# First head pair prepared inside the projection's last chunk, mask constants loaded there, second pair's values copied between the third and fourth pooled group

**Profile.** The page is one execution under the profiler, slowest core; times in us unless marked ns, Lnnn a source line. Parts: engine busy times, 40 slices in busy tenths (PEclk is TensorE's granted clock), DMA queues, the critical chain, the costliest instruction groups (busy, mean ns, idle before and its releaser), DMA issues. The chain is left out here.

```text
span 1426.1 us, 18630 instructions
## 1 busy us (share of the span) xinstructions
PE 1348.5 (95%) x6666; PEld 1102.3 (77%) x6666; DVE 831.4 (58%) x947; ACT 732.8 (51%) x820; POOL 334.8 (23%) x171
## 2 busy tenths in 40 slices
PE   8999999999799998999999799999999999999995
PEld 5778888888688887687888478887777777777773
DVE  4401111610166554655345688888888888888883
ACT  5312111222176665312343577777777777777772
POOL 0200000000183000000000423354454444555421
PEclk9999999999899999999999899999999999999997
DMA  5221111221210001343531899999999999999992
GB/s 223 83 102 67 54 49 44 89 102 52 88 41 31 1 0 28 115 148 106 183 138 74 314 340 368 371 365 358 361 369 372 369 369 365 368 356 358 362 326 60
DMA packets 74109, 284.18 MB, mean 199 GB/s; under 512 B 17489, under 2 KB 18897, under 8 KB 49489
## 3 DMA queue, kind: packets, MB, share of 16 engines
q1 hardware_dynamic: 59088, 256.31, 48.9%
q0 software_dynamic: 9216, 16.81, 4.7%
q10 hardware_dynamic: 5760, 10.49, 1.9%
HBM read 264.67 MB, written 35.65 MB: 211 GB/s over the span
## 5 line engine op out<-in xcount | busy, mean ns | idle before, releaser
L1510 DVE TENSOR_TENSOR moe_w_lo<-raw,moe_w_hi 128x2048 fp32r<-128x2048 f32 x192 | 436.2, 2291 | 74.1 <-ACT moe_w_hi L1506 74.1
L1506 ACT CAST moe_w_hi<-raw 128x2048 fp32r<-128x2048 f32 x192 | 359.3, 1909 | 70.0 <-DMA raw<-in_w_exp_gate_dram 49.8
L166 DVE TENSOR_TENSOR w_in_lo<-w_in_raw,w_in_hi 128x1024 f32 (+1 forms) x26 | 31.9, 1225 | 229.2 <-ACT w_in_hi L156 227.9
L106 PE MATMUL proj_acc_ps<-w_in_hi,h_hi 128*128 x384 | 149.6, 389 | 0.0
L107 PE MATMUL proj_acc_ps<-w_in_hi,h_lo 128*128 x384 | 149.4, 389 | 0.0
L108 PE MATMUL proj_acc_ps<-w_in_lo,h_hi 128*128 x384 | 149.4, 389 | 0.0
L1480 POOL DMA_INDIRECT out_dram<-moe_y,moe_out_row_of x32 | 61.1, 1909 | 202.0 <-ACT moe_y L1577 202.0
L106 PE MATMUL moe_gate_ps<-moe_w_hi,moe_xt_hi 128*128 128x512 f32 x256 | 105.1, 410 | 3.2 <-DVE moe_gate_rows L1787 2.2
L106 PE MATMUL moe_y_ps<-moe_w_hi,moe_ht_hi 128*128 128x512 f32 x256 | 101.8, 398 | 2.1 <-DVE moe_ht_lo L1557 2.1
L106 PE MATMUL moe_up_ps<-moe_w_hi,moe_xt_hi 128*128 128x512 f32 x256 | 103.6, 405 | 0.0
L108 PE MATMUL moe_y_ps<-moe_w_lo,moe_ht_hi 128*128 128x512 f32 x256 | 101.5, 396 | 0.0
(11 more groups left out here) (263 smaller groups left out, 2671.7 us busy)
## 6 DMA issues: line engine op xcount, KB each, us to landing
raw<-in_w_exp_gate_dram SPq DMA_DIRECT2D x64, 1024.0 KB, 13.4
raw<-in_w_exp_up_dram SPq DMA_DIRECT2D x64, 1024.0 KB, 13.4
raw<-in_w_exp_down_dram SPq DMA_DIRECT2D x64, 1024.0 KB, 11.9
w_in_raw<-in_w_in_dram SPq DMA_DIRECT2D x30, 512.0 KB, 3.4
merge_gate<-gates_scratch SPq DMA_DIRECT2D x32, 256.0 KB, 3.3
gates_scratch<-proj_staged ACTq DMA_DIRECT2D x24, 256.0 KB, 2.4
norm_x<-in_x_dram SPq DMA_DIRECT2D x8, 512.0 KB, 10.8
out_x<-in_x_dram SPq DMA_DIRECT2D x8, 512.0 KB, 5.8
```

The source lines that it names most:

```text
L106: nc.tensor.matmul(out, a_hi, b_hi, start=first, stop=False)
L166: eng.tensor_tensor(self.lo[:, c % 2, q * self.SL:(q + 1) * self.SL, :], self.raw[:, q % 2] if raw is None else raw, self.hi[:, c % 2, q * ...
L1506: self.nc.scalar.copy(self.w_hi[:, h, :], self.raw[:, h, :]).then_inc(self.w_hi_done[h], 1)
L1510: eng.tensor_tensor(self.w_lo[:, h, :], self.raw[:, h, :], self.w_hi[:, h, :].bitcast(F32), ALU.subtract).then_inc(self.w_lo_done[h], 1)
```

**Old kernel.**

| | before |
|---|---|
| time, median of 3 runs | 1428.82 us (1425.62 to 1431.52) |
| profiled execution: its time, its span | 1427.95 us, 1426.1 us |
| TensorE busy | 1348.5 us, 95% of the span |
| VectorE, ScalarE, GpSimd busy | 831.4 us, 732.8 us, 334.8 us |
| TensorE busy from 379.70 to 394.50 us, granted clock | 6.63 of 14.80 us, 0.65 |
| TensorE busy from 394.50 to 436.00 us (first pair), granted clock | 39.10 of 41.50 us, 0.96 |
| TensorE busy from 436.00 to 477.00 us (second pair), granted clock | 37.52 of 41.00 us, 1.00 |
| load of the exponential's table on ScalarE at 395.05 us | 1.28 us |

**Computes.**

```python
h = _rmsnorm(x, norm1_g[layer])
proj = h @ w_in[layer]
q, k, v, u, gate_a, gate_p = jnp.split(proj, splits, axis=-1)
q = _rmsnorm(q.reshape(b_, s_, N_HEADS, HEAD_DIM), q_norm_g[layer])
k = _rmsnorm(k.reshape(b_, s_, N_HEADS, HEAD_DIM), k_norm_g[layer])
...
attn = _dilated_attention(q, k, v).transpose(0, 2, 1, 3).reshape(b_, s_, ATTN_WIDTH).astype(x.dtype)
y_a = attn @ w_attn_out[layer]
y_p = _pool_mixer(u, w_pool_mix[layer], pool_scale[layer]) @ w_pool_out[layer]
merged = jax.nn.sigmoid(gate_a) * y_a + jax.nn.sigmoid(gate_p) * y_p
x = x + merged @ w_o[layer]
h2 = _rmsnorm(x, norm2_g[layer])
x = x + _hier_moe(h2, ...)
```

**Change tried.**

`qk_st`, `q_split`, `k_hi`, `k_lo`, `masked` and `prob` get fixed places over buffers that the last chunk of `project` no longer uses. The identity, the mask's table and the norm weights are loaded after the last weights of the projection. In chunk 6, VectorE scales the first pair's q and k, TensorE turns them ahead of the tiles 2 and 5, ScalarE and VectorE split them. `project` no longer ends with a wait for its stores; `attend` does. The sums of squares are taken in 8 steps of half the size, since `sq` is half as large. In `attend`, the load of u is issued first, GpSimd blanks only the 16 padding columns, ScalarE makes one small exponential at the start, and the second pair's values are copied between the third and the fourth pooled group. The pairs' helpers become methods of `HeadPair`. The diff, cut to its core:

```diff
+class HeadPair:
+
...
+        with nc.sbuf_tensor("pair_below", [P, below // 4], F32, side="left"), ExitStack() as place:
+            t = Scope(nc, place, "pair")
+            self.q_split = t.sb("q_split", [P, 2, S], F32R)
+            self.k_hi = t.sb("k_hi", [P, 2, S], F32R)
+            self.k_lo = t.sb("k_lo", [P, 2, S], F32R)
+            self.masked = t.sb("masked", [P, 2, S])
+            self.prob = t.sb("prob", [P, 2, S])
+            self.qk_st = t.sb("qk_st", [P, 2, TT, 2, 2, HD])
...
+    def open(self, ctx, soft):
+        nc, m = self.nc, Scope(self.nc, ctx, "pair")
+        right = [ctx.enter_context(nc.sbuf_tensor(f"pair_{n}", [P, k], F32, side="right"))
+                 for n, k in (("ident", P), ("norm_g", 2), ("scale_g", 2), ("staged", 2 * NW), ("log_held", S))]
+        self.ident, self.norm_g, self.scale_g, _, self.log_held = right
+        self.staged = right[3][:].rearrange("p (b n) -> p b n", b=2)
+        self.id_loaded, self.g_loaded, self.log_loaded = m.sem("id_loaded"), m.sem("g_loaded"), m.sem("log_loaded")
+        self.g_scaled, self.qk_staged = m.sem("g_scaled"), m.sem("qk_staged")
+        self.qk_turned, self.qk_hi_done, self.qk_lo_done = m.sem("qk_turned"), m.sem("qk_hi_done"), m.sem("qk_lo_done")
+        self.stored = soft.sems("pair_stored", 2)
+
+    def load(self, sp, consts, q_norm_g, k_norm_g):
+        sp.dma_start(self.ident[:], consts[:, C_ID:C_ID + P]).then_inc(self.id_loaded, 16)
+        sp.dma_start(self.log_held[:], consts[:, C_LOG:C_LOG + S]).then_inc(self.log_loaded, 16)
+        for i, g in enumerate((q_norm_g, k_norm_g)):
+            for a in range(2):
+                sp.dma_start(self.norm_g[a * HD:(a + 1) * HD, i:i + 1], g[0].unsqueeze(1)).then_inc(self.g_loaded, 16)
+
+    def scale_norms(self, dve):
+        dve.wait_ge(self.g_loaded, 64)
+        self.nc.vector.tensor_scalar(self.scale_g[:, 0:1], self.norm_g[:, 0:1], HD ** -0.5, None, ALU.mult
+                                     ).then_inc(self.g_scaled, 1)
+        self.nc.vector.tensor_copy(self.scale_g[:, 1:2], self.norm_g[:, 1:2]).then_inc(self.g_scaled, 1)
+
+    def stage_qk(self, dve, qkv, rqk, hp, s, twice):
+        wait(dve, self.qk_turned, hp * 8)
+        self.nc.vector.tensor_tensor(
+            self.qk_st[:, s, :, :, twice],
+            qkv[:, s, :, bass.ds(hp * P, P)].rearrange("p t (a e) -> p t a e", a=2),
+            rqk[:, s, :, bass.ds(hp * 2, 2)].unsqueeze(3).to_broadcast([P, TT, 2, HD]),
+            ALU.mult).then_inc(self.qk_staged, 1)
+
+    def turn_qk(self, pe, score, hp, a, s):
+
+        pe.wait_ge(self.qk_staged, hp * 4 + s * 2 + 2)
+        for t in range(TT):
+            half = t // (TT // 2)
+            if a and t % (TT // 2) == 0:
+                pe.wait_ge(self.qk_lo_done, hp * 8 + s * 2 + half + 1)
+            last = self.nc.tensor.transpose(score[s][:, t * P:(t + 1) * P],
+                                            self.qk_st[:, s, t, a].rearrange("p two e -> p (two e)"), self.ident[:])
+            if t % (TT // 2) == TT // 2 - 1:
+                last.then_inc(self.qk_turned, 1)
+
+    def qk_upper(self, act, score, hp, a, s):
+        for half in range(2):
+            cols = slice(half * NW, (half + 1) * NW)
+            act.wait_ge(self.qk_turned, hp * 8 + a * 4 + s * 2 + half + 1)
+            self.nc.scalar.activation((self.q_split, self.k_hi)[s][:, a, cols], score[s][:, cols], ACT.Copy,
+                                      scale=self.scale_g[:, s:s + 1]).then_inc(self.qk_hi_done, 1)
+
+    def qk_lower(self, dve, score, hp, a, s):
+
+        low = slice(HD, P) if s == 0 else slice(0, P)
+        hi, lo = (self.q_split, self.q_split) if s == 0 else (self.k_hi, self.k_lo)
+        for half in range(2):
+            cols = slice(half * NW, (half + 1) * NW)
+            dve.wait_ge(self.qk_hi_done, hp * 8 + a * 4 + s * 2 + half + 1)
+            self.nc.vector.scalar_tensor_tensor(
+                out=lo[low, a, cols], in0=score[s][low, cols], scalar=self.scale_g[low, s:s + 1],
+                in1=hi[low, a, cols].bitcast(F32), op0=ALU.mult, op1=ALU.subtract).then_inc(self.qk_lo_done, 1)
+
...
@@ -347,14 +426,16 @@
         m = Scope(nc, ctx, "proj")
         CH = 7
         QT, SL, w_hi, w_lo = w.QT, w.SL, w.hi, w.lo
-        staged = m.sb("staged", [P, 2, NW])
-        sq = m.sb("sq", [P, 4 * AW])
+        staged = hp.staged
+        sq = m.sb("sq", [P, 2 * AW])
         ssq = m.sb("ssq", [P, 2 * TT * NH])
         var = m.sb("var", [P, 2 * TT * NH])
         dev = m.sb("dev", [P, 2 * TT * NH])
         acc = [m.ps(f"acc{b}", [P, NW]) for b in range(4)]
+        score = [m.ps(f"score{b}", [P, S]) for b in range(2)]
         projected, evacuated = m.sem("projected"), m.sem("evacuated")
-        stored = m.sems("stored", 2)
+        stored = hp.stored
+        rstd_done = m.sem("rstd_done")
         var_done, dev_done, chain = m.sem("var_done"), m.sem("dev_done"), m.sem("chain")
         block = ctx.enter_context(nc.Block())
 
@@ -368,6 +449,7 @@
                 load(c, c * NW - NW)
             with sp.Fori(4, CH) as c:
                 load(c, c * NW)
+            hp.load(sp, consts, q_norm_g, k_norm_g)
 
         @block.scalar
         def _(act):
@@ -390,6 +472,10 @@
 
             def gate_chunk(c, more):
                 for t in range(TT):
+                    if not more and t in (3, 6):
+                        act.wait_ge(hp.g_scaled, 2)
+                        for s in range(2):
+                            hp.qk_upper(act, score, 0, t // 6, s)
                     to_dram(c, t, gates_dram[t * P:(t + 1) * P, bass.ds(c * NW - 4 * NW, NW)],
                             ACT.Sigmoid, c * 4 - 12 + t // 2)
                     if more:
@@ -410,8 +496,6 @@
             act.wait_ge(var_done, 1)
             nc.scalar.activation(dev[:], var[:], ACT.Sqrt).then_inc(dev_done, 1)
             gate_chunk(CH - 1, False)
-            for b in range(2):
-                act.wait_ge(stored[b], 16 * TT // 2 * (CH - 3))
 
...
             dve.wait_ge(evacuated, 8 * 3)
             for s in range(2):
-                for b in range(2):
-                    half = qkv[:, s, b * 4:(b + 1) * 4, :].rearrange("p t n -> p (t n)")
-                    link(nc.vector.tensor_tensor(sq[:], half, half, ALU.mult))
-                    at = (s * 2 + b) * 4 * NH
-                    link(nc.vector.tensor_reduce(ssq[:, at:at + 4 * NH], sq[:].rearrange("p (a e) -> p a e", e=HD),
+                for b in range(TT // 2):
+                    two = qkv[:, s, b * 2:(b + 1) * 2, :].rearrange("p t n -> p (t n)")
+                    link(nc.vector.tensor_tensor(sq[:], two, two, ALU.mult))
+                    at = (s * TT + b * 2) * NH
+                    link(nc.vector.tensor_reduce(ssq[:, at:at + 2 * NH], sq[:].rearrange("p (a e) -> p a e", e=HD),
                                                  AX_X, ALU.add))
             nc.vector.tensor_scalar(var[:], ssq[:], 1.0 / HD, EPS, ALU.mult, ALU.add).then_inc(var_done, 1)
             with dve.Fori(5, CH) as c:
                 for q in range(QT):
                     w.lower(dve, c + 1, q)
             dve.wait_ge(dev_done, 1)
-            link(nc.vector.reciprocal(rqk[:].rearrange("p a b c -> p (a b c)"), dev[:]))
+            nc.vector.reciprocal(rqk[:].rearrange("p a b c -> p (a b c)"), dev[:]).then_inc(rstd_done, 1)
+            hp.scale_norms(dve)
+            dve.wait_ge(hp.g_scaled, 2)
+            dve.wait_ge(rstd_done, 1)
+            dve.wait_ge(projected, 8 * (CH - 1))
+            for s in range(2):
+                for twice in range(2):
+                    hp.stage_qk(dve, qkv, rqk, 0, s, twice)
+            for a in range(2):
+                for s in range(2):
+                    hp.qk_lower(dve, score, 0, a, s)
 
         @block.tensor
         def _(pe):
@@ -451,8 +545,11 @@
                                             h_hi[:, k, toks], h_lo[:, k, toks], k == 0, k == KC - 1)
                     last.then_inc(projected, 1)
 
-            def tokens_first(c):
+            def tokens_first(c, turns=()):
                 for t in range(TT):
+                    if (t - 2) // 3 in turns and t % 3 == 2:
+                        for s in range(2):
+                            hp.turn_qk(pe, score, 0, (t - 2) // 3, s)
                     pe.wait_ge(evacuated, c * 8 + t - 3)
                     toks = slice(t * P, (t + 1) * P)
                     for k in range(KC):
@@ -463,11 +560,13 @@
                     last.then_inc(projected, 1)
 
             columns_first()
-            with pe.Fori(1, CH) as c:
+            with pe.Fori(1, CH - 1) as c:
                 tokens_first(c)
-
...
-        ident = m.sb("ident", [P, P])
-        log_held = m.sb("log_held", [P, S])
+        m.sb("pair", [P, heads.SIZE])
+        ident, masked, prob = heads.ident, heads.masked, heads.prob
+        q_split, k_hi, k_lo = heads.q_split, heads.k_hi, heads.k_lo
+        log_held = heads.log_held
...
```

(108 more changed lines are left out.)

**Outcome.** About level: a run takes 0.42% less time than it did.

| | before | after |
|---|---|---|
| median | 1428.7 us (1425.62 to 1432.06, 16 runs) | 1421.9 us (1417.01 to 1428.73, 16 runs) |
| ratio, 95% interval | | 0.9958 [0.9945, 0.9971] |
| profiled execution: time, span | 1427.95 us, 1426.1 us | 1419.78 us, 1417.8 us |
| TensorE busy, mean granted clock | 1348.5 us, 0.980 | 1347.6 us, 0.982 |

The median is 6.8 us lower (1428.7 - 1421.9). The profiled execution gained 8.3 us. TensorE does the same work; it is idle for less time. Two later measurements of the same kernel gave 0.9926 and 0.9939; they are told with the experiments.

A forecast was written before the change was run, and what follows sets the result against it. The prediction took TensorE to bound the kernel on both sides of the change. Savings of 8.9 us before the first score, 1.4 for the values' wait and 0.7 in the first steps total 11 of 1428.8: 1418 us, range 1413.5 to 1423.5.

The forecast's parts named there:

- the 0.5% that it had called likeliest: Whole kernel: faster by over 0.5%, given a chance of 0.82; within 0.5% had 0.14, slower 0.04.
- Scores can start 1.6 us after the last product instead of 14.8: Start of the attention block: last evacuation 0.60 us, its issue 0.34 and half a microsecond of block change replace 14.8 us.
- The 32 transposes cost 4.3 us: Last projection chunk: transposes moved before two tiles cost TensorE as in a later pair, 2.13 us for 16, 4.3 for 32.
- this part of the sum: Gap between last projection product and first score: 14.8 - 1.6 - 4.3 = 8.9 us saved.
- The copies should stop nobody: Last projection chunk: ScalarE's copies, 1.27 us for two, and VectorE's work lie beside tiles of about 5.4 us, delaying nobody.
- the ways named for ending at 1426 us: Copies hold TensorE up in the last chunk, or the block's end still costs the store; later memory-heavy stages absorb the rest.
- The constants load: Gap before the first score: TensorE waits 8.3 us, put down to the mask and ratio loads.
- The table load, the second head's keys and the clock: 0.7 us: First attention steps: exponential's table load (1.28 us) and second head's keys wait leave; with a shorter clock dip, 0.7 us.
- TensorE waits 1.4 us for the second pair's values; that wait goes: Second pair: TensorE's 1.4 us wait for GpSimd's values copy goes, as the copy now runs ahead of the fourth pooled group.
- The shift should pass to the end: Later stages: the earlier start reaches the kernel's end, because every later stage starts when its predecessor ends; total 11 us.

**Why the prediction was right in direction and where its size came from.**

The prediction was 11 us faster, 1418 us, with 1413.5 to 1423.5 as the range. The first measurement gave 1421.9 us, 6.8 us faster (ratio 0.9958), inside the range, but just short of the 0.5% that it had called likeliest; two repetitions gave 1417.6 and 1418.81 us. The cause of the gain is that the first head pair is scaled, turned and split beside projection tiles that TensorE computes anyway, instead of in a chain with TensorE mostly idle. Put back into the attention block, with everything else of the change kept, that preparation took the kernel to 1430.21 us, against 1428.89 us of the kernel before. In the traces, 8.1 of the 11.0 us by which the second pair starts earlier are this, and the other 2.9 us stayed when the preparation was put back: mostly (2.2 us) the store, for which the projection no longer waits at its end. Up to 0.8 us of the 8.1 may belong to that kernel alone, where VectorE's scaling of q and k ran beside a copy of GpSimd's and took 5.47 instead of 4.63 us.

Point by point:

- "Scores can start 1.6 us after the last product instead of 14.8": right, 1.4 us in the trace. The named parts (0.60, 0.34 and half a microsecond for the change of block) add up to 1.44 and not to 1.6; the half microsecond came from no row, and 0.4 us lay between the issue's end and the new block (385.78 to 386.19).
- "The 32 transposes cost 4.3 us": too much. They stretch two tiles by 1.77 us each, 3.5 us together. The price came from the length of a row, 2.13 us for 16, but a row ends behind the start of the next product: that one began 1.97 us after it (431.74 to 433.71). With 3.5 us for the transposes and 1.4 us at the change of block this part of the sum is 9.8 us, not 8.9.
- "The copies should stop nobody": right. ScalarE, after four copies, still waited 1.95 us for TensorE's next tile. So neither of the ways named for ending at 1426 us, these copies or a store still paid at the end of the block, came about.
- "The constants load" as a cause of the gap, from the 8.3 us wait put down to the mask and ratio loads: mostly wrong as a reason, harmless for the sum. With the loads done inside the projection but the preparation left in the attention block, the first score still came 10.9 us after the block began, against 11.2, and the first transpose came 1 us earlier. TensorE's wait stood for several conditions, the store, the scaled q and k and the loads, and the row named only the last of them.
- "The table load, the second head's keys and the clock: 0.7 us": 1.2 us measured, the first pair going from 42.3 to 41.1 us. The wait for the second head's keys, 1.0 us before, is most of it: the four kernels with that wait took 42.3, 41.9, 42.1 and 42.5 us, and the four traces without it (three of the kernel after, one of it with the copy put back) all took 41.1 us. Of the four kernels with the wait, the kernel before had a clock of 0.96 there and the others 1.00, so what the clock gave in the first pair does not stand out of the scatter. In the gap ahead of it the clock counted for little: dummy products that held it at 1.00 instead of 0.72 shortened the gap by 0.7 us, to 11.6, and by the second pair 0.2 us were left of that. The Trainium skill, in "TensorE: Matmul & The Clock Gate", section "HAM oscillation — how this bites in real kernels", puts the penalty at half of the time at the low clock. By that rule the 6.9 us at half clock there (twice 0.28 of 12.3 us) would have cost an estimated 3.4 us. The trace does not agree, with its 0.7 us: VectorE was busy for 9.9 of the 10.9 us between the block's start and the first score, so the slower products stretched little that anybody waited for.
- "TensorE waits 1.4 us for the second pair's values; that wait goes": this is the step that failed. The wait went (1.4 us for the weights, 1.1 us for the product itself) and nothing was gained. With only this copy moved in the kernel before, the transposes behind that product waited 0.91 us for ScalarE instead, from the pair's first score to its first output turned it was 8.47 us against 8.46, and the kernel took 1427.8 us against 1428.89, no difference that the runs can show.
- What the prediction missed about that copy is its real worth: it protects the rest. With the copy alone put back behind the fourth pooled group, TensorE waited 9.65 us for the values, because GpSimd's four groups then end at 439.0 us (440.9 before) while TensorE reaches the second pair 10 us earlier, and the time was 1429.62 us, with no gain left that the runs can show. Neither part alone moved the time by a measurable amount (ratios 0.9994 and 1.0010); together they gave 0.9926 to 0.9958.
- "The shift should pass to the end": nearly. All three traces of the kernel after are 11.0 us ahead of the kernel before at the second pair's first score, counted from the same point of the projection, and 10.3 us ahead of the kernel before with only the values' copy moved. The spans ended 8.3, 9.4 and 10.4 us earlier. The medians of all runs differ by 9.0 us (1419.8 of 34 against 1428.8 of 52), those of the first measurement by 6.8.

That the 11.0 us at the second pair equal the 11 of the prediction is luck in part. The transposes and the change of block cost 0.9 us less than counted and the first pair gave 0.5 us more, and these two made up for the 1.4 us of the values' wait, which never came.

What happened to the last 2 us is only partly known. The traces show no stage that takes them back. From the last score to the end of the span the three executions of the kernel after took 872.1 to 873.8 us and the five of the other kernels 870.6 to 875.3, so the later, memory-heavy stages did not absorb the shift. Ahead of everything that was compared, at the first q chunk, the one trace of the kernel before was early: 118.2 us, against 118.5 to 120.1 in the other seven. Of the 2.7 us that the first trace of the kernel after lacks, 1.6 lie there; but this says nothing about the medians.

Times go with the mean granted clock in both kernels. The 16 runs of the kernel after with a clock of 0.984 or more have a median of 1417.9 us and the 6 runs at 0.978 or less one of 1427.7; of the kernel before it is 1426.0 us (12 runs) and 1432.7 (8 runs). The Trainium skill says in "TensorE: Matmul & The Clock Gate", section "What's actually happening", that the count of matmuls run at the low clock differs from run to run of one kernel; the traces here agree, with the merge and routing stretch at 0.95, 0.97 and 0.97 in three executions of the kernel after. The first 16 runs of the kernel after had a median clock of 0.981, the next 18 one of 0.984, and the difference between the measurements goes with that. Whether a low stretch that vanished at the start of the attention block tends to turn up later was not shown: no run here fixed the clock, and the scatter of single traces is as large as the missing 2 us.

**What to carry to other kernels.**

A chain of small steps at a block's start, with the bound engine idle, is worth moving beside the work before it: its price is only what the bound engine itself executes, here 3.5 us for a gap that shrank by 13.3. Before counting on the shift, look which engine off the path runs to its own timetable (here GpSimd, done at 439 us although TensorE came 10 us earlier) and whether the bound engine needs it later: the 9.65 us wait it caused was no row of the profile before. And a short wait is worth its length only if no other engine is ready just as late; read what the next instruction would wait for.

**What the runs showed of the hardware.**

- The stretches at half clock differ from execution to execution of one unchanged kernel, and its time goes with its mean granted clock (0.976 to 0.988): 1416.05 to 1429.41 us in 34 runs, over a range wider than the effect under study. The medians of 16, 6 and 12 runs of it lay 6.8, 11.3 and 9.9 us below those of the kernel before.
- A halved clock in a stretch that another engine bounds can be nearly free: 0.72 against 1.00 over some 12 us shortened the stretch by 0.7 us and moved the start of the next pair by 0.2 us.
- With no store or load to wait for, 1.47 us pass from the last product of the projection to the first of the attention block; 0.60 us of evacuation and 0.34 us for issuing its store lie inside.
- VectorE and GpSimd slowed each other when both read `qkv`: VectorE's four scaling steps took 5.47 us instead of 4.63 and GpSimd's copy 1.80 us instead of 1.04, in both kernels where they ran at the same time; in the four other kernels, where they did not, both had the shorter times.
